# Tile 4 of a hybrid encoder layer: from the stages ahead of the expert gathers into the stages woven between them

## The chip, the core and the metric

One core of a Trainium2 chip runs the whole program. The metric is device microseconds of one execution, the median of several. Five engines work side by side, each in its own order: PE (matmul), DVE (vector), ACT (scalar), POOL (GpSimd, which issues the gathers here) and SP (which issues most other DMAs). Semaphores tie them together.

## The reference, cut to what matters

One layer of a streaming encoder in float32, for a prompt of 1024 tokens (8 tiles of 128) and a sample of 32 tokens (a ninth tile, NT = 8):

```
h   = RMSNorm(x) * (1 + scale1) + shift1
qkv | z | a | b | qB | kB | vB = h @ w_in                # 1024 x 3592
oA  = gated DeltaNet(conv4(qkv), z, a, b)                # state runs from tile to tile; sample has its own
oB  = (softmax(q1 k1) - lambda softmax(q2 k2)) v         # block-causal; sample sees 1024 cached keys
x   = x + gate1 * (concat(oA, oB) @ w_out)
h2  = RMSNorm(x) * (1 + scale2) + shift2
x   = x + gate2 * PEER(h2)      # per token 8 heads x top 16 of 16384 experts: 128 rows of u, 128 of v
y   = RMSNorm(x)
```

PEER (its 128 experts per token) gathers 128 rows of `peer_u` and 128 of `peer_v` for every token, 1024 floats each.

## The kernel before, in words

The program has a front and a stream. The **front** works on tiles 0 to FRONT-1 (five of them), phase after phase: `condition` (modulation vectors), `project` (input projection, convolution, norms; L417 is its matmul), `deltanet` (delta rule; L754 and L767 are products of its level loop) and `attend_first` (attention, output projection and residual of these tiles, with tile 0's routing woven in).

The **stream** runs over 1056 *slots*, 128 per prompt tile and 32 for the sample. In slot c POOL issues two gathers of 128 rows (L1935 from `peer_u`, five buffers; L1938 from `peer_v`, eight buffers). DVE takes the dot of the u rows with h2 (L2107), ACT applies gelu (L2025) and makes a diagonal matrix of the coefficient (L2010), and PE adds the weighted v rows into PSUM (L2060: two matmuls of 512 columns, two passes each in float32, so four instructions). In slots chosen by `EVERY` (`on_dve`) DVE weights the v rows instead (L2089).

Everything else is woven between slots by hand. Every woven step has a place in slots, and `weave` emits, on each engine, the slot work and the steps in the order of their places; PE's slot work runs LAG = 4 slots behind. An engine executes in that order, so a step that waits holds all slot work behind it. The stages are, in order: `Router` for tiles 1 to FRONT-1 (each in 52.5 slots, starting 30.5 slots apart), `Projection` of the later tiles from PROJECT_AT, `Delta` from DELTA_AT, `Attention` from ATTEND_AT, and `Router` for those later tiles from ROUTE_AT, each tile's routing ending at the slot in which its gathers begin (tile t at slot 128 t). Here PROJECT_AT, DELTA_AT, ATTEND_AT, ROUTE_AT are 145, 292, 427, 604, and tiles 5, 6, 7 and the sample go through these stages. The stages reuse each other's SBUF: SP runs through a stage's DMAs to the end, waits for their landing, clears its semaphores and only then increments `entered`, for which the first step of the next stage waits on every engine (L2910).

`Projection` works in *units*: twelve blocks of 128 columns of q, k and v to be convolved, with all tokens of the late tiles as the moving operand (L2382), then one unit per tile and group of 512 columns (z, qB, kB, vB; L2385). `Delta` runs seven levels per tile, four hops of HOP slots each (PE, ACT, PE, DVE), and starts a tile every `apart` slots. `Attention` places one head every `step` slots; offsets within a head are in slots. `HELD` = FRONT routed tiles keep their indices. `in_psum(t)` says whether a tile's h2 is read from PSUM or from SBUF by the dots; `from_router(t)` whether it comes straight from the router.

Of the kernel before, what the change touches and what calls it, by code (L numbers as in the profile page):

```python
# [15 lines left out]
P = 128  # L16
# [22 lines left out]
FRONT = 5  # L39
# [228 lines left out]
def project(nc, g, d):  # L268

    with ExitStack() as ctx, Memory(nc, ctx) as m:  # L270
# [121 lines left out]
        def _(pe):  # L392
# [31 lines left out]
            products(LAST, 0, more=False)  # L424

        @block.vector
        def _(dve):
# [47 lines left out]
def deltanet(nc, g, d):  # L475
# [11 lines left out]
    with ExitStack() as ctx, Memory(nc, ctx) as m:  # L487
# [73 lines left out]
        def iterations(eng, body):  # L561

            body(-1, 1, False, False, True)
            body(0, 0, True, False, True)
            with eng.Fori(0, (LAST - 2) // 2) as j:
                body(2 * j + 1, 1, True, True, True)
                body(2 * j + 2, 0, True, True, True)
            body(LAST - 1, 1, True, True, True)
            body(LAST, 0, True, True, False)
            body(LAST + 1, 1, False, True, False)  # L570
# [47 lines left out]
        def _(pool):  # L618
# [37 lines left out]
            with pool.Fori(0, LAST // 2) as j:  # L656
                levels(2 * j + 1, 1)
                levels(2 * j + 2, 0)

# [313 lines left out]
PROJECT_AT, DELTA_AT, ATTEND_AT, ROUTE_AT = 145, 292, 427, 604  # L973
# [49 lines left out]
class Attention:  # L1023
# [5 lines left out]
    def __init__(self, nc, g, d, m, t0, t1, wout, V, base, step):  # L1029
        self.g, self.d = g, d  # L1030
# [87 lines left out]
    def sync(self, sp, more=()):  # L1118
# [7 lines left out]
        def queries():  # L1126
            for tl in tiles[:-1]:
                yield self.at(H * (tl + 1), -8.8 - self.step)
# [718 lines left out]
def in_psum(t):  # L1847

    return t == 0 or t >= FRONT
# [315 lines left out]
class Projection:  # L2165
# [4 lines left out]
    XB, YB, TB = (2, 3), (4, 5, 2, 3), (6, 7)  # L2170
    BLOCKS, GROUPS, ZED, TAIL = 12, 3, 3, 4
    TAPS = 2 * (CONV_W - 1) * 12

    def __init__(self, nc, g, d, m, t0, base, total, kept):
# [7 lines left out]
        self.cols = self.long + LS  # L2182
        self.wide = self.cols + 2 * (CONV_W - 1)
# [10 lines left out]
        self.cS = m.sb("cS2", [P, 2, P])  # L2194
        self.tails = m.sb("tails", [P, 2, CONV_W - 1, 12])
        self.ends = m.sb("ends", [self.TAPS, P])
        self.sq = m.sb("sqp", [P, n, P])
        self.ss = m.sb("ssp", [P, 2, n])
        self.rs = m.sb("rsp", [P, 2, n])
        names = ("zeroed small_in taps_psum taps_sb normal hT_psum hT_sb y_psum y_sb tapped sum silu t_psum squares mean root rstd normed v_rows "  # L2200
                 "wab_in ends_psum ends_sb out_stored")
# [11 lines left out]
    def stored(self, k):  # L2213

        return max(0, k - self.units.index((5, 0)) + 1)

    def sync(self, sp):
# [9 lines left out]
        def streams():  # L2227
# [7 lines left out]
            sp.wait_ge(s["zeroed"], 2)  # L2235
# [34 lines left out]
    def scalar(self, act):  # L2270
        g, s, n = self.g, self.s, self.n
        PS, long = g["PS"], self.long
# [9 lines left out]
        def products():  # L2282
            for k, (c, i) in enumerate(self.units):
                yield self.at(k, self.step / 2 + 1.5)
                act.wait_ge(s["y_psum"], k + 1)
                y = PS[:, self.YB[k % 4], :]
                if c < self.GROUPS:
# [4 lines left out]
                    act.activation(yT[:, 3:3 + long], y[:, 0:long], ACT.Copy)  # L2292
                    act.activation(yT[:, 6 + long:6 + long + LS], y[:, long:long + LS], ACT.Copy)
                    act.activation(self.tails[:, 0, :, k], y[:, long - 3:long], ACT.Copy)
                    act.activation(self.tails[:, 1, :, k], y[:, long + LS - 3:long + LS], ACT.Copy)
# [10 lines left out]

        def convolved():
            for k in range(self.BLOCKS):
# [7 lines left out]
                act.activation(self.cS[:, k % 2, 0:LS], acc[:, 3 + long:3 + long + LS], ACT.Silu).then_inc(s["silu"], 1)  # L2316
                yield self.at(k, self.step / 2 + 9)
                act.wait_ge(s["t_psum"], k + 1)
                if k < 8:
                    some(act, s["root"], k)  # L2320
                    for i in range(n):
                        last = act.activation(self.sq[:, i, :], bank[:, i * P:(i + 1) * P], ACT.Square, accum_out=self.ss[:, k % 2, i:i + 1])
# [5 lines left out]
                else:  # L2328
                    act.activation(self.rows[:, :, 2, k % 4, :], bank.rearrange("p (t c) -> p t c", t=n), ACT.Copy).then_inc(s["v_rows"], 1)
# [8 lines left out]
    def tensor(self, pe):  # L2338
        g, s, n = self.g, self.s, self.n
        PS, ident = g["PS"], g["ident"]  # L2340
# [18 lines left out]
        def products():  # L2359
            for k, (c, i) in enumerate(self.units):  # L2360
                yield self.at(k)
                bank = PS[:, self.YB[k % 4], :]
                some(pe, s["y_sb"], k - 3)
                if k == 0:
                    pe.wait_ge(s["hT_sb"], n)
                if c == self.TAIL:
# [7 lines left out]
                    continue  # L2374
                order = c if c < self.TAIL else c - 1
# [12 lines left out]
        def back():  # L2388
            for k in range(self.BLOCKS):
# [7 lines left out]
                for i in range(n):  # L2397
                    rows = self.cT[:, k % 2, i * P:(i + 1) * P] if i < n - 1 else self.cS[:, k % 2, :]
                    last = pe.transpose(bank[:, i * P:(i + 1) * P], rows, ident[:, :])
# [10 lines left out]
    def vector(self, dve):  # L2410
# [4 lines left out]
        def start():  # L2415
            yield 0.5
            dve.memset(self.xt[:, n - 1, :], 0.0).then_inc(s["zeroed"], 1)
            dve.memset(self.cS[:, :, :], 0.0).then_inc(s["zeroed"], 1)
# [14 lines left out]
        def convolved():  # L2433
            for k in range(self.BLOCKS):
# [14 lines left out]
                if k < 8:  # L2449
# [7 lines left out]
                    dve.tensor_tensor(self.rows[:, :, k // 4, k % 4, :], PS[:, self.TB[k % 2], :].rearrange("p (t c) -> p t c", t=n),  # L2457
# [682 lines left out]
```

## Time and profile before

| | us |
|---|---|
| median of 3 runs | 4168.43 (4166.49 to 4176.21) |
| the profiled execution: its time | 4169.79 |
| the profiled execution: its span | 4168.1 |
| first dot (slot 0) | 935.8 |
| last dot (slot 1055) | 4136.1 |

The profile has a page and a trace that can be asked for views. A view of stretches has one line per stretch: busy time and instruction count of each engine, the granted TensorE clock as a share of full speed, the mean busy share of the 16 DMA engines, and GB/s. A line of a DVE dot stands for two instructions (the operation and the read of its accumulator), so the count of L2107 in a stretch is twice the number of slots dotted in it.

### The profile page before, as it was taken

How to read it: one execution, taken by the hardware profiler on the slowest of the kernel's cores; microseconds unless marked ns; L12 is line 12 of the kernel's file. 1: busy time of each engine (PE TensorE's matmuls, PEld its weight loads, DVE VectorE, ACT ScalarE, POOL GpSimd, SP SyncE). 2: the span in 40 equal slices, each digit the busy share in tenths (PEclk: the TensorE clock that was granted, in tenths of full speed). 3: DMA queues.
4: the chain of work that ended last, by engine and by line, in shares of the span. 5: the costliest groups of instructions: out<-in, count | busy, mean ns of one | idle time of the engine just before them, and what ended most of it. 6: DMA issues, size and time to landing. Idle time of an engine off the chain costs nothing.

```text
span 4168.1 us, 37298 instructions
## 1 busy us (share of the span) xinstructions
PE 3273.0 (79%) x11175; PEld 1733.6 (42%) x11175; DVE 2560.5 (61%) x5796; ACT 1087.8 (26%) x2875; POOL 2312.6 (55%) x2226
## 2 busy tenths in 40 slices
PE   8797875857998677986898678787689779769766
PEld 1343763635555233432564234343444235225322
DVE  0232643454898877656786577575856855755764
ACT  1122324222222234212232244432121121121111
POOL 0000320014666766767777676667577777777774
PEclk9899887978999888998999799998899999999998
DMA  9422313219999998999999999999899999999997
GB/s 356 168 101 99 112 62 111 71 63 395 327 331 331 364 367 320 408 369 390 353 367 381 392 354 343 351 329 402 293 402 409 393 401 409 401 393 409 407 364 285
DMA packets 388793, 1311.24 MB, mean 315 GB/s; under 512 B 43004, under 2 KB 47412, under 8 KB 387447
## 3 DMA queue, kind: packets, MB, share of 16 engines
q0 software_dynamic: 308224, 1121.23, 70.3%
q1 hardware_dynamic: 70136, 166.03, 10.7%
q10 hardware_dynamic: 10240, 21.66, 1.4%
q8 instruction: 90, 1.47, 0.1%
q14 instruction: 103, 0.84, 0.1%
HBM read 1275.66 MB, written 37.42 MB: 315 GB/s over the span
## 4 chain that ended last, share of the span: by engine, by line
POOL 21%; DMA 19%; PE 18%; DVE 9%; issue 9%; ACT 2%; SPq 0%; DVEq 0%; ACTq 0%; POOLq 0%
DMA ubuf<-in_peer_u,idx 16%; POOL vbuf L1938 11%; PE PS L2060 10%; POOL ubuf L1935 10%; DVE ubuf L2107 4%; PE PS L1704 2%; PE PS L1387 1%; DMA ckeys<-rest_scratch 1%; DMA ubuf<-in_peer_u,idx_s 1%; PE PS L1323 1%; PE PS L2382 1%; ACT diag L2010 0%; DMA out_new_gdn_s<-S 0%; PE PS L1359 0%; DVE ti L1786 0%
## 5 line engine op out<-in xcount | busy, mean ns | idle before, releaser
L2060 PE MATMUL PS<-vbuf,diag 128*128 128x512 f32 x3692 | 1839.8, 638 | 460.6 <-ACT diag L2010 389.2
L1938 POOL DMA_INDIRECT vbuf<-in_peer_v,idx x1024 | 1087.7, 1062 | 580.8 <-PE PS L2060 330.1
L1935 POOL DMA_INDIRECT ubuf<-in_peer_u,idx x1024 | 1075.9, 1051 | 353.6 <-issue 284.8
L2060 PEld LDWEIGHTS PS<-vbuf,diag 128*128 128x128 f32 x3692 | 707.9, 204 | 1348.7 <-issue 763.4
L2107 DVE SCALAR_TENSOR_TENSOR ubuf<-ubuf,PS 128x1024 f32<-128x1024 f32 x544 | 662.9, 1219 | 510.5 <-DMA ubuf<-in_peer_u,idx 450.0
L2107 DVE SCALAR_TENSOR_TENSOR ubuf<-ubuf,h2e 128x1024 f32<-128x1024 f32 x512 | 624.0, 1222 | 370.8 <-DMA ubuf<-in_peer_u,idx 369.4
L2025 ACT ACTIVATE dots<-dots 128x2 f32<-128x2 f32 x528 | 107.2, 203 | 1997.3 <-DVE ubuf L2107 1996.8
L1704 PEld LDWEIGHTS PS<-h2T,wq 128*128 128x128 f32 x2304 | 290.4, 193 | 99.3 <-issue 95.8
L2010 ACT ACTIVATE diag<-ident,dots 128x128 f32<-128x128 f32 x923 | 319.9, 386 | 11.5 <-PE PS L2060 11.3
L1704 PE MATMUL PS<-h2T,wq 128*128 128x128 f32 x2304 | 293.4, 276 | 9.8 <-ACT qhT L1649 7.4
L417 PE MATMUL PS<-w_in_sb,hT 128*128 128x512 f32 (+1 forms) x640 | 253.7, 555 | 4.0 <-DVE hT L437 2.9
L417 PEld LDWEIGHTS PS<-w_in_sb,hT 128*128 128x128 f32 x640 | 116.5, 192 | 138.7 <-issue 137.6
L2089 DVE SCALAR_TENSOR_TENSOR yacc<-vbuf,dots,yacc 128x1024 f32<-128x1024 f32 x129 | 165.8, 1285 | 4.6
L1906 POOL DMA_DIRECT2D g<-modrows_scratch x2 | 1.4, 676 | 298.3 <-POOLq L99 298.3
L621 POOL MEMSET tri<- 128x128 f32 x1 | 0.2, 204 | 286.8 <-POOLq L99 286.8
L1387 PE MATMUL PS<-wout,mT 128*128 128x512 f32 x288 | 141.6, 627 | 14.7 <-ACT mT L1257 13.3
L1323 PE MATMUL PS<-KT,qz 128*128 128x512 f32 (+3 forms) x224 | 104.1, 582 | 18.6 <-DVE sc L1435 15.5
L2385 PE MATMUL PS<-wst,hT 128*128 128x512 f32 x256 | 118.1, 597 | 0.0
L240 PE MATMUL PS<-wada,cS 128*2 128x512 f32 x192 | 91.7, 634 | 18.8 <-DMA wada<-in_w_ada 18.8
L2025 ACT ACT_TABLE_LOAD x81 | 103.9, 1283 | 1.3
L653 POOL TENSOR_TENSOR lb<-bm,lvl 128x512 f32<-128x512 f32 x35 | 51.0, 1492 | 87.4 <-PE PS L754 74.4
L2077 DVE TENSOR_TENSOR dots<-dots,gate 128x2 f32<-128x2 f32 x512 | 81.3, 159 | 28.5 <-ACT dots L2025 28.5
(432 smaller groups left out, 3441.1 us busy)
## 6 DMA issues: line engine op xcount, KB each, us to landing
wada<-in_w_ada SPq DMA_DIRECT2D x12, 2048.0 KB, 12.7
wq<-in_peer_wq SPq DMA_DIRECT2D x12, 2048.0 KB, 31.8
ubuf<-in_peer_u,idx POOLq DMA_INDIRECT x1024, 7.4
vbuf<-in_peer_v,idx POOLq DMA_INDIRECT x1024, 7.4
w_in_sb<-in_w_in ACTq DMA_DIRECT2D x7, 2048.0 KB, 18.2
wst<-in_w_in SPq DMA_DIRECT2D x7, 2048.0 KB, 18.8
sh<-pre_scratch SPq DMA_DIRECT2D x15, 768.0 KB
wout<-in_w_out SPq DMA_DIRECT2D x2, 4096.0 KB, 21.1
```

Of the source, the lines that this page charges most:

```text
L417: last = pe.matmul(PS[:, n % 6, 0:w], hT[:, p, k, :], g["w_in"][:, k, c:c + w], start=(k == 0), stop=(k == DC - 1))
L1323: last = pe.matmul(SK[:, a:a + cw], qz[:, j, :], KT[:, h, c:c + cw], start=True, stop=True)
L1387: last = pe.matmul(PS[:, self.YB, :], mT[:, k, :], self.wout[:, k, c * 512:(c + 1) * 512], start=(k == 0), stop=(k == DC - 1))
L1704: last = pe.matmul(PS[:, self.QBANK[b % len(self.QBANK)], j * P:(j + 1) * P], self.weights(c, n), self.h2T[:, c, :], start=(c == 0), stop= ...
L1935: pool.indirect_dma_start(out=g["ubuf"][:, c % RU, :], out_offset=None, in_=d["peer_u"][0], in_offset=bass.IndirectOffsetOnAxis(ap=at, axi ...
L1938: pool.indirect_dma_start(out=g["vbuf"][:, c % RV_, :], out_offset=None, in_=d["peer_v"][0], in_offset=bass.IndirectOffsetOnAxis(ap=at, ax ...
L2010: act.activation(g["diag"][:, at % DIAGS, :], g["ident"][:, :], ACT.Copy, scale=g["coef"][:, n:n + 1]).then_inc(f["diag"], 1)
L2025: act.activation(g["acts"][:, of], g["dots"][:, of], ACT.Gelu).then_inc(f["gelu"], 1)
L2060: last = pe.matmul(PS[:, h, :], g["diag"][:, (at - 1) % DIAGS, :], g["vbuf"][:, c % RV_, h * 512:(h + 1) * 512], start=(n == 0), stop=(n = ...
L2089: dve.scalar_tensor_tensor(g["yacc"][:, :], rows, by, g["yacc"][:, :], ALU.mult, ALU.add).then_inc(f["summed"], 1)
L2107: dve.scalar_tensor_tensor(g["ubuf"][:, c % RU, :], g["ubuf"][:, c % RU, :], 1.0, h2, ALU.mult, ALU.mult, accum_out=g["dots"][:, lo + n:lo ...
L2385: last = pe.matmul(bank, self.hT[:, j, i * P:(i + 1) * P], self.w[:, order % 2, j, :], start=(j == 0), stop=(j == DC - 1))
```

## The change

FRONT becomes 4: tiles 0 to 3 stay in the front, and tile 4 joins 5, 6, 7 and the sample in the woven stages, which get new places, steps and offsets. The loops of the front that run over pairs of tiles get an unrolled end for the odd count. In `Projection` five tiles make 544 columns, which no longer fit a PSUM bank of 512: each convolved unit takes two banks of 272 columns and the buffering falls from four banks to two pairs; the sample's q, k, v leave the transposes of the blocks and get three units of their own (`SAMPLE`); squares are written over `cT`, which adds a wait for `mean` ahead of the Silu. In `Attention` a factor `pace` scales the offsets of a head. `in_psum` now holds for tile 0 only if its slots end by PROJECT_AT, which they don't.

```diff
-FRONT = 5
+FRONT = 4
...
-PROJECT_AT, DELTA_AT, ATTEND_AT, ROUTE_AT = 145, 292, 427, 604
+PROJECT_AT, DELTA_AT, ATTEND_AT, ROUTE_AT = 115, 222, 335, 478
...
     def at(self, n, off=0):
         late = 2 * self.step if self.t1 > NT and n >= H * (NT - self.t0) else 0
-        return self.base + late + n * self.step + off
+        return self.base + late + n * self.step + off * self.pace
...
     def at_values(self, n, off):
 
-        return self.at(n, 3 * self.step - 5.8 + off)
+        return self.at(n, off - 5.8) + 3 * self.step
...
 def in_psum(t):
 
-    return t == 0 or t >= FRONT
+    return t >= FRONT or number(t + 1, 0) <= PROJECT_AT
...
-    XB, YB, TB = (2, 3), (4, 5, 2, 3), (6, 7)
-    BLOCKS, GROUPS, ZED, TAIL = 12, 3, 3, 4
+    XB, YB, TB = (2, 3), ((4, 5), (2, 3)), (6, 7)
+    BLOCKS, GROUPS, ZED, TAIL, SAMPLE = 12, 3, 3, 4, 8
...
-        self.units += [(self.TAIL, 0)] + [(c, i) for c in (5, 6, 7) for i in range(n)]
+        self.units += [(self.SAMPLE, c) for c in range(3)] + [(self.TAIL, 0)] + [(c, i) for c in (5, 6, 7) for i in range(n)]
         self.base, self.step = base, (total - base - 10) / len(self.units)
...
+        def sample(k, c):
+
+            bank = self.bank(k)
+            yield self.at(k, 1.5)
+            act.wait_ge(s["y_psum"], k + 1)
...
+            for h in range(H):
+                last = act.activation(self.sqs[:, c, h, :], bank[0:LS, h * P:(h + 1) * P], ACT.Square, accum_out=self.sss[:, c, h:h + 1])
...
                 some(act, s["t_psum"], k - 1)
-                if k == 0:
-                    act.wait_ge(s["zeroed"], 2)
+                some(act, s["mean"], min(k - 1, 8))
...
-                bank = PS[:, self.YB[k % 4], :]
-                some(pe, s["y_sb"], k - 3)
+                bank = self.bank(k)
+                some(pe, s["y_sb"], k - 1)
...
                     if c < self.GROUPS:
-                        last = pe.matmul(bank[:, 0:self.cols], self.w[:, order % 2, j, i % 4 * P:(i % 4 + 1) * P], self.hT[:, j, 0:self.cols],
-                                         start=(j == 0), stop=(j == DC - 1))
+                        for x, b in enumerate(self.YB[k % 2]):
+                            last = pe.matmul(PS[:, b, 0:half], self.w[:, order % 2, j, i % 4 * P:(i % 4 + 1) * P], self.hT[:, j, x * half:(x + 1) * half],
+                                             start=(j == 0), stop=(j == DC - 1))
...
-    HOP = 1.2
+    HOP = 0.8
     LEVEL = 4 * HOP
...
-            stage(PROJECT_AT, lambda m: Projection(nc, g, d, m, FRONT, 14, 154, kept))
-            stage(DELTA_AT, lambda m: Delta(nc, g, d, m, FRONT, 15, 21.6, kept))
-        stage(ATTEND_AT, lambda m: Attention(nc, g, d, m, FRONT, NTILES, None, None, 17, 7.0))
+            stage(PROJECT_AT, lambda m: Projection(nc, g, d, m, FRONT, 16, 116, kept))
+            stage(DELTA_AT, lambda m: Delta(nc, g, d, m, FRONT, 14, 14.4, kept))
+        stage(ATTEND_AT, lambda m: Attention(nc, g, d, m, FRONT, NTILES, None, None, 16, 4.7, 0.66))
```

## Rows read from the trace of the kernel before

**Rows 1.** Top of the page: the span.

```profile
span 4168.1 us, 37298 instructions
```

**Rows 2.** Stretches: length, busy us of PE, PEld, DVE, ACT, POOL (instructions), clock, DMA share, GB/s.

```profile
936.00:1325.00 389.00, 335.06 (x1539) 213.30 (x1539) 309.20 (x954) 94.25 (x241) 239.50 (x230) 0.93 0.94 350
936.00:1421.00 485.00, 407.01 (x1766) 249.82 (x1767) 396.17 (x1217) 116.66 (x299) 307.51 (x292) 0.93 0.94 346
1421.00:1895.00 474.00, 375.70 (x920) 175.01 (x919) 319.20 (x550) 134.29 (x391) 326.47 (x297) 0.89 0.97 368
1895.00:2294.00 399.00, 335.59 (x1330) 193.04 (x1329) 286.21 (x576) 119.52 (x311) 307.93 (x276) 0.94 0.99 374
2294.00:2879.00 585.00, 445.40 (x1293) 216.67 (x1294) 394.92 (x687) 218.10 (x502) 402.06 (x359) 0.90 0.95 358
2879.00:3025.00 146.00, 97.93 (x415) 59.84 (x415) 108.42 (x308) 27.64 (x67) 80.06 (x71) 0.80 0.87 326
3025.00:4136.00 1111.00, 879.46 (x2550) 416.34 (x2548) 697.86 (x1694) 222.32 (x700) 812.82 (x848) 0.96 1.01 399
```

**Rows 3.** Chain of waits, 936 to 1421 us, shares by line.

```profile
by line: PE PS L2060 20.5%; DMA ubuf<-in_peer_u,idx 17.1%; PE PS L1704 16.4%; DVE ubuf L2107 9.3%; POOL vbuf L1938 6.1%; POOL ubuf L1935 4.7%; issue 4.2%; DVE ti L1786 2.6%; DVE tv L1779 2.0%; PE PS L1690 1.8%; DVE scr L1774 1.8%; DVE scr L
```

**Rows 4.** Lines L417, L754: durations ns min/median/max, first and last start us.

```profile
L417 PE MATMUL PS<-w_in_sb,hT x640: 173/592/1192, 138.3 to 395.7; 128*128 128x512 f32 x140, 128*128 128x8 f32 x20
...
L754 PE MATMUL PS<-ident,lb x40: 275/275/580, 438.1 to 557.5; 128*128 128x128 f32 x40
```

**Rows 5.** Stretch from tile 4's first scores to the front's end.

```profile
816.80:917.00 100.20, 66.19 (x200) 38.92 (x200) 70.25 (x199) 22.53 (x61) 0.00 (x0) 0.74 0.07 23
```

**Rows 6.** DVE by line there: busy us, mean ns, idle before and releaser.

```profile
L1441 DVE TENSOR_REDUCE mx<-sc 128x2 f32<-128x1280 f32 x4 | 5.9, 1474 | 0.0
L1430 DVE TENSOR_SCALAR sc<-PS,cfar 128x384 f32<-128x384 f32 x8 | 4.9, 606 | 2.8 <-PE PS L1323 2.8
...
L1435 DVE SCALAR_TENSOR_TENSOR sc<-PS,bias 128x256 f32<-128x256 f32 x8 | 3.3, 413 | 0.0
...
L1493 DVE TENSOR_TENSOR yat<-PS,g 128x512 f32<-128x512 f32 x4 | 2.7, 683 | 17.8 <-PE PS L1387 17.8
```

**Rows 7.** Chain of waits in order of time: start us, us, what.

```profile
1552.90 2.81 PE PS L2382 x8
...
2841.37 3.43 PE PS L1387 x8
...
2923.08 6.25 PE PS L1704 x56
```

**Rows 8.** Stretches, dots L2107 alone: length, DVE busy (instructions), clock, DMA share, GB/s.

```profile
1421.00:1467.00 46.00, 15.32 (x25) 0.80 1.03 400
1467.00:1652.00 185.00, 66.22 (x110) 0.86 0.90 336
1652.00:1895.00 243.00, 98.70 (x160) 0.92 1.00 387
2294.00:2362.00 68.00, 21.39 (x35) 0.78 0.99 397
2580.00:2780.00 200.00, 70.81 (x116) 0.93 0.92 341
```

**Rows 9.** Instructions in time around `entered` of Attention (SP, then DVE).

```profile
2279.69 0.32 SPq L2544 DMA_DIRECT2D oa_scratch<-oat  x1
...
2300.07 0.35 SPq L1100 DMA_DIRECT2D qk_rows<-rest_scratch  x1
...
2300.11 0.27 DVE L1170 MEMSET qz<- 128x256 f32 x1 [7.93 <-SPq L2910]
```

**Rows 10.** Waits, 1940 to 2280 us: total us, times, longest.

```profile
PEld PS L2719 <- DVE lb L2873: 19.8, 13, 3.2
```

**Rows 11.** Stretches, tile ubuf alone: length, DVE busy, POOL busy (instructions), clock, DMA.

```profile
1000.00:1363.00 363.00, 136.73 (x224) 112.91 (x110) 0.97 0.92 335
1363.00:1418.00 55.00, 19.71 (x33) 19.96 (x17) 0.84 0.94 337
```

More of the change, by code:

```diff
@@ L423, in _ @@
                 products(2 * j + 1, 1)
-            products(LAST, 0, more=False)
+            for t in range(LAST // 2 * 2, LAST):
+                products(t, t % 2)
+            products(LAST, LAST % 2, more=False)
         @block.vector
@@ L470, in _ @@
                     l2norm(t)
+            for t in range(LAST // 2 * 2, LAST):
+                modulate(t + 1, (t + 1) % 2)
+                conv(t)
+                l2norm(t)
             conv(LAST)
@@ L564, in iterations @@
             body(0, 0, True, False, True)
[L565 to L570, printed above, removed]
+            for t in range(1, LAST + 2):
+                body(t, t % 2, t <= LAST, True, t < LAST)
         block = m.block()
@@ L658, in _ @@
                 levels(2 * j + 2, 0)
+            for t in range(LAST // 2 * 2 + 1, LAST + 1):
+                levels(t, t % 2)
         @block.scalar
@@ L2283, in products @@
             for k, (c, i) in enumerate(self.units):
+                if c == self.SAMPLE:
+                    yield from sample(k, i)
+                    continue
                 yield self.at(k, self.step / 2 + 1.5)
                 act.wait_ge(s["y_psum"], k + 1)
-                y = PS[:, self.YB[k % 4], :]
+                y, y2 = (PS[:, b, :] for b in self.YB[k % 2])
                 if c < self.GROUPS:
@@ L2320, in convolved @@
                     some(act, s["root"], k)
-                    for i in range(n):
-                        last = act.activation(self.sq[:, i, :], bank[:, i * P:(i + 1) * P], ACT.Square, accum_out=self.ss[:, k % 2, i:i + 1])
+                    for i in range(n - 1):
+                        last = act.activation(self.cT[:, k % 2, i * P:(i + 1) * P], bank[:, i * P:(i + 1) * P], ACT.Square, accum_out=self.ss[:, k % 2, i:i + 1])
                     last.then_inc(s["squares"], 1)
@@ L2328, in convolved @@
                 else:
[L2329 removed]
+                    act.activation(self.rows[:, 0:n - 1, 2, k % 4, :], bank[:, 0:long].rearrange("p (t c) -> p t c", t=n - 1), ACT.Copy).then_inc(s["v_rows"], 1)
         def ends():
@@ L2374, in products @@
                     continue
+                if c == self.SAMPLE:
+                    pe.wait_ge(s["silu"], 4 * i + 4)
+                    for h in range(H):
+                        last = pe.transpose(bank[0:LS, h * P:(h + 1) * P], self.cS[:, 4 * i + h, :], ident[:, :])
+                    last.then_inc(s["y_psum"], 1)
+                    continue
                 order = c if c < self.TAIL else c - 1
@@ L2396, in back @@
                 bank = PS[:, self.TB[k % 2], :]
-                for i in range(n):
-                    rows = self.cT[:, k % 2, i * P:(i + 1) * P] if i < n - 1 else self.cS[:, k % 2, :]
-                    last = pe.transpose(bank[:, i * P:(i + 1) * P], rows, ident[:, :])
+                for i in range(n - 1):
+                    last = pe.transpose(bank[:, i * P:(i + 1) * P], self.cT[:, k % 2, i * P:(i + 1) * P], ident[:, :])
                 last.then_inc(s["t_psum"], 1)
@@ L2456, in convolved, with sample @@
                     dve.wait_ge(s["rstd"], k + 1)
-                    dve.tensor_tensor(self.rows[:, :, k // 4, k % 4, :], PS[:, self.TB[k % 2], :].rearrange("p (t c) -> p t c", t=n),
-                                      bc(self.rs[:, k % 2, :].unsqueeze(2), [P, n, P]), ALU.mult).then_inc(s["normed"], 1)
-        return [start(), tiles(), convolved()]
+                    dve.tensor_tensor(self.rows[:, 0:n - 1, k // 4, k % 4, :], PS[:, self.TB[k % 2], 0:self.long].rearrange("p (t c) -> p t c", t=n - 1),
+                                      bc(self.rs[:, k % 2, :].unsqueeze(2), [P, n - 1, P]), ALU.mult).then_inc(s["normed"], 1)
+        def sample():
+            for c in range(2):
+                k = self.units.index((self.SAMPLE, c))
+                yield self.at(k, 2)
+                dve.wait_ge(s["s_squares"], c + 1)
+                dve.tensor_scalar(self.sss[:, c, :], self.sss[:, c, :], EPS, None, ALU.add).then_inc(s["s_mean"], 1)
+                yield self.at(k, 3)
+                dve.wait_ge(s["s_root"], c + 1)
+                dve.reciprocal(self.rss[:, c, :], self.rss[:, c, :]).then_inc(s["s_rstd"], 1)
+        return [start(), tiles(), convolved(), sample()]
 class Delta:
```

57 lines of the change are left out of this document (37 added, 20 removed).

## The prediction, made before the changed kernel was run

> **What bounds the kernel now.** I read the top of the page first: the profiled execution has a span of 4168.1 us [rows 1], with 1.7 us around it (its time is 4169.79 us, and the median of the runs shown is 1.4 us lower). Then I cut the span into stretches at the first dots (L2107) of certain slots [rows 2]. Before slot 0, which is dotted at 936 us, nothing is gathered, and one tile after the other goes through projection, delta rule and attention. From slot 640, at 3025 us, only gathers, their arithmetic and one routing per tile are left: 416 slots (3 tiles of 128 and 32 for the sample) take 1111 us, 2.67 us each, at 399 GB/s and a DMA share of 1.01. One slot gathers 2 x 128 rows of 4 KB, 1.049 MB, which is 2.63 us at 399 GB/s. So a bare slot is bound by DMA, and I take 2.63 us as its floor. Every stretch between 936 and 3025 us is dearer: 2089 us for 640 slots, where 640 x 2.63 = 1683 us would do. The 406 us over the floor are what the woven work costs now.
>
> Next I asked what sets those stretches. In slots 0 to 145, where four tiles are routed, the chain of waits is shared among weighting on PE, gathers in flight, routing on PE and dots on DVE [rows 3]: no single resource. I compare demands there. Four passes of a weighting, 429 ns each (8 passes in 3.43 us [rows 7]), are 1.72 us per slot; a routing has 256 passes of L1704 at 112 ns (56 in 6.25 us [rows 7]) and some 5 us more, 34 us. PE's demand is 145 x 1.72 + 4 x 34 = 385 us; DMA's is 346 GB/s x 485 us / 399 = 421 us; DVE is busy 396 us [rows 2]. The stretch takes 485 us, **1.15 times its largest demand**. I use that ratio where PE, DVE and DMA are about equally loaded. Where DMA leads clearly it is lower: the delta stretch has 374 x 399 / 399 = 374 us of DMA against 313 us on PE (135 slots of which 120 on PE, and 4 x 26.8 us: 112 products of 128 columns a tile, two passes each, and 2 us) and takes 399 us, 1.07 [rows 2]. The z, q, k and v units of the projection have 80 slots and 4 weight blocks of 2.1 MB, 210 + 21 us of DMA, and take 243 us, 1.05 [rows 8].
>
> **The front: what the change removes.** Projection: 640 passes for five tiles start between 138.3 and 395.7 us [rows 4], 51.5 us a tile, with nothing beside them: 51.5 us go. Delta rule: level 0 of the five tiles starts between 438.1 and 557.5 us [rows 4], four intervals of 30 us: 30 us go. Attention and tile 0's routing share the end: from tile 4's first scores to the last residual row lie 100.2 us with DVE busy 70.25 us [rows 5]. Tile 4's part of that is 5.9 + 4.9 + 3.3 us of score reads and maxima, a residual like the 2.7 us of L1493 (half of two operations) [rows 6], and for mixing, output copies and norms an estimate of 7 us: 24 us. What stays is 46.4 us of routing and of tile 3's end. The 17.8 us that DVE waits for tile 4's output product [rows 6] go too; of the other 12 us idle some stay. I take 52 us for what stays, so 48 us go (42 to 54). Sum: **129.5 us, bounds 120 to 136**. The unrolled loops cost instructions only; I give them nothing, since PE's passes hide the other engines there.
>
> **The woven stages: what the change adds.** I go through the new slots, each stretch against its demand.
>
> (a) Slots 0 to 115 take 389 us now [rows 2]. From slot 95.5 on tile 4's routing goes, about 20 of its 52 slots, some 9 us; tile 0's dots read h2 from SBUF instead of PSUM, for which I add 5 us. 385 us, bounds 372 to 400.
>
> For that 5 us the trace has two rows: issuing a gather of the first table takes 112.91 / 110 = 1.03 us while tile 0 is dotted from PSUM, 19.96 / 17 = 1.17 us while tile 1 is dotted from SBUF [rows 11]. With POOL on the path it would be 0.148 us x 2 x 115 = 34 us; POOL has 11% of the chain here [rows 3], hence 5. The Trainium skill ("SBUF — State Buffer", section "Who interferes with whom") says that a DVE instruction with two SBUF inputs contends with a GpSimd instruction that reads SBUF, and that the loser waits for the whole instruction. That rule speaks against this edit, and the two rows agree with it in sign; taken as the bound it is the third rival below.
>
> (b) Slots 115 to 222, projection of five tiles in 36 units 2.5 slots apart (29 units, 4.48 slots apart, before). The first 16 slots I price as the first 12.5 now, 46 us [rows 8]: 3.6 us each, 57 us. A convolved unit has 16 passes of 416 columns at 351 ns now (8 in 2.81 us [rows 7]); it gets 32 of 272, 229 ns by columns, 7.3 us. With 2.5 slots (half of them weighted on DVE) at 0.55 x 1.72 and four transposes it needs 10.1 us of PE; DVE, with four taps over 547 columns, is near 9 us. So PE leads, where DMA led before (185 us for 55 slots [rows 8], 1.15 times its 145 + 16 us for gathers and three weight blocks). Twelve units x 10.1 x 1.15 = 139 us. The 20 other units need 16 x 0.429 + 2.4 = 9.2 us each, times 1.05: 193 us. Eleven slots with little beside them, 2.8 us each: 31 us. Sum 420 us for 107 slots (now 474 for 147); bounds 401 to 448.
>
> (c) Slots 222 to 335, delta rule: PE 101 x 1.72 + 5 x 26.8 = 308 us, DMA 113 x 2.63 + 21 = 318 us, DVE 278 (it is busy 286 us for 135 slots and four tiles now: 1.4 us a slot, 24 us a tile). Balanced, so 318 x 1.15 = 366 us; 1.07 would be 339. With 10 us for the handover from the projection (units end two slots before DVE's first gate; six before): 376 us, bounds 339 to 395.
>
> (d) Slots 335 to 478, attention. Dense heads (tiles 6 to 8) take 200 us for 58 slots now [rows 8], 24.1 us per 7-slot head, for 19.8 us of PE (9.3 weighting; 10.5 scores, values, transposes and a quarter of the output product). At 4.7 slots a head PE needs 16.7 us, DMA 12.4: 12 x 16.7 x 1.15 = 230 us; tiles 4 and 5, with 14.3 and 15.1 us, 4 x 29.4 x 1.15 = 135 us. The start costs 3.9 us a slot now (68 us for 17.5 [rows 8]); 16 slots less one key block's round trip, 58 us. The pause before the sample's heads, 9.4 slots, 27 us; the last 24 slots 66 us. The handover: SP's last delta stores go out at 2279.7 us and its first attention load at 2300.1; DVE, three slots behind, stood 7.93 us [rows 9]. The new numbers leave no slot between, so it stands up to 20.4 us: 12 us more. Sum 528 us (now 585 for 177 slots); bounds 482 to 565.
>
> (e) Tile 4's routing before slot 512 has 29 slots, tile 5's had 31. That stretch takes 146 us for 36 slots [rows 2], set by the wait for SP, 8.4 MB of weights and the routing itself; two slots fewer: 141 us, bounds 130 to 155. The route's DMAs queue behind the stage's last stores on SP as before.
>
> (f) Slots 512 to 640 become bare slots with one routing: 128 x 2.64 = 338 us.
>
> Sum: 385 + 420 + 376 + 528 + 141 + 338 = 2188 us against 2089: **the stream grows by 99 us**. From slot 640 on nothing changes. 4169.8 - 129.5 + 99 = 4139 us, and 1.4 us less for the median: **4138 us**.
>
> **Rivals.** *Light weave*: tile 4's work falls into idle time, and the denser stages keep the ratio of the emptier ones, 1.06. Then (a) to (f) are 380 + 409 + 344 + 494 + 138 + 338 = 2103 us, 14 us more than now, and the time is 4053 us. For it: PE's granted clock is 0.92 to 0.96 where PE is fed steadily and 0.86 in the convolved units, where it stands more [rows 2, 8], so a busier PE may lose less. Against it: 1.15 and 1.22 are what the stretches with several loaded engines show.
>
> *Slots too short for the hops* (slower): the numbers give a hop of the delta levels 0.8 slots instead of 1.2, a head's offsets two thirds, a convolved unit 2.5 slots instead of 4.5. The engines run in order, so a consumer that comes too early stops its engine with all slot work behind it: PE already waits 19.8 us in 13 pieces for the delta levels' DVE [rows 10], and the dense heads run at 1.22 of PE's demand. If the balanced stretches take 1.25 of it, (b) grows by 12, (c) by 32 and (d) by 32 us: 4214 us. It decides from 1.21, where 43 us more are lost.
>
> *Shared port*: if POOL paces tile 0, the rest of the 34 us is paid: 4167 us, no change. Against it: 2.67 us a slot is what two issues at 1.03 us and their gaps need, and these slots take 3.4 us.
>
> **How the numbers follow.** Forecast 0.44 (4105 to 4175), light weave 0.26 (4020 to 4105), too-short slots 0.22 (4185 to 4260), shared port 0.08. A measurement tells 0.3%, 12.5 us, from no change. The forecast's part under 4156 is 0.34 and the rest 0.10: faster 0.34 + 0.26 = 0.60, same 0.10 + 0.08 = 0.18, slower 0.22. The range 4065 to 4205 cuts about a tenth from the light case and a tenth from the slow one.
>
> **What would show it.** The first dot comes near 806 us instead of 936. Slot 115 comes 385 us after it, slots 115 to 222 take 420 us with PE the engine that is never idle for long in the convolved units, 222 to 335 take 376, 335 to 478 take 528, and DVE stands about 20 us at the start of attention. The forecast is wrong if the stretches' sum up to slot 640 is within 20 us of 2089 (light weave), or if PE's idle time behind DVE and ACT in the delta and attention stretches exceeds a quarter of them (too-short slots).

## The result: 1% slower, and where the time went

The changed kernel takes 4215.5 us (median of 7 runs, 4206.8 to 4217.6) against 4170.8 us for the kernel before on the same chip: ratio 1.0105, 95% interval 1.0091 to 1.0120. It is slower; forecast were 4138 us and faster, with 4065 to 4205 as the range. The rows below are of its profiled execution, which took 4219.8 us.

Page of the kernel after, top line; then its front: the first line asks for all instructions of line 417 (the projection) and of 758 (level products; 754 before), with the start of the first and the last one, to be held against [rows 4]:

```profile
span 4218.0 us, 37674 instructions
...
L417 PE MATMUL PS<-w_in_sb,hT x512: 173/592/1222, 137.9 to 342.6; 128*128 128x512 f32 x150, 128*128 128x8 f32 x21
...
L758 PE MATMUL PS<-ident,lb x32: 275/275/377, 384.6 to 474.3; 128*128 128x128 f32 x32
```

The first dot comes at 795.1 us instead of 935.8: the front saves **140.7 us**. The projection ends 53 us earlier, and the last level 0 starts 83 us earlier (474.3 against 557.5), so the delta rule saves 30; the other 58 us are attention and routing.

The stream after, cut at the slots of the prediction (columns as in [rows 2]; slots 0, 115, 131, 145, 161, 181, 222, 335, 478, 512, 640):

```profile
795.00:1179.00 384.00, 317.11 (x1342) 192.81 (x1342) 302.69 (x923) 86.20 (x227) 275.62 (x226) 0.91 0.94 345
1179.00:1237.00 58.00, 35.39 (x93) 17.90 (x92) 41.43 (x89) 9.80 (x23) 39.80 (x36) 0.79 1.03 400
1237.00:1302.00 65.00, 59.78 (x216) 41.20 (x215) 30.35 (x54) 22.55 (x83) 32.20 (x29) 0.95 0.85 304
1302.00:1419.00 117.00, 79.79 (x264) 56.52 (x262) 53.86 (x93) 49.52 (x150) 33.14 (x34) 0.80 0.48 162
1419.00:1498.00 79.00, 64.10 (x181) 32.64 (x181) 49.52 (x82) 42.08 (x90) 45.61 (x43) 0.94 0.86 307
1498.00:1647.00 149.00, 149.00 (x380) 71.74 (x381) 77.99 (x124) 17.73 (x57) 92.42 (x79) 0.95 0.92 327
1647.00:2035.00 388.00, 321.86 (x1476) 202.49 (x1474) 278.69 (x574) 124.26 (x306) 258.52 (x235) 0.93 0.92 335
2035.00:2578.00 543.00, 426.21 (x1328) 215.57 (x1329) 362.23 (x633) 224.76 (x505) 318.07 (x286) 0.92 0.86 314
2578.00:2729.00 151.00, 98.30 (x413) 59.76 (x412) 108.25 (x308) 28.01 (x67) 74.74 (x68) 0.81 0.83 311
2729.00:3070.00 341.00, 279.67 (x809) 133.84 (x808) 218.74 (x538) 68.53 (x217) 251.80 (x260) 0.94 1.01 399
```

| part | slots | forecast us | after us | miss |
|---|---|---|---|---|
| front | | -129.5 | -140.7 | -11 |
| (a) | 0 to 115 | 385 | 384 | -1 |
| (b) projection | 115 to 222 | 420 | 468 | **+48** |
| (c) delta rule | 222 to 335 | 376 | 388 | +12 |
| (d) attention | 335 to 478 | 528 | 543 | +15 |
| (e) tile 4's routing | 478 to 512 | 141 | 151 | +10 |
| (f) | 512 to 640 | 338 | 341 | +3 |

The misses add up to 76 us, and 4139 + 76 = 4215; the other 4 us of the profiled 4219.8 come after slot 640, on which nothing was changed. The odd line is the fourth, slots 145 to 161: 117 us for 16 slots, 7.3 us each, where **no engine is busy for more than 80 us**, the 16 DMA engines have a share of 0.48, and PE's granted clock is 0.80. Neither throughput nor gathers set this stretch. The waits there (total us, times, longest), and the chain of waits by line, as the view prints it:

```profile
POOL vbuf L1942 <- PE PS L2064: 85.2, 9, 13.6
DVE ssp L2491 <- ACT cT L2356: 68.6, 7, 12.0
ACT yT L2306 <- PE PS L2423: 46.1, 6, 9.1
...
PE PS L2439 <- ACT cS L2350: 37.1, 6, 8.3
ACT cT L2349 <- DVE accT L2487: 19.4, 6, 4.4
...
by line: PE PS L2423 26.0%; DVE accT L2487 12.3%; issue 11.5%; PE PS L2064 8.8%; DVE ubuf L2111 6.6%; ACT cT L2356 5.9%; PE PS L2439 5.7%; DVE yacc L2093 5.5%; ACT L2029 4.7%; DVE accT L2482 2.6%; ACT yT L2307 1.9%; ACT cS L2350 1.1%; ACT L
```

DVE waits for ACT's squares, ACT for PE's product, PE for ACT's Silu, ACT for DVE's taps: a ring. One block of it in time (start us, us, instruction, idle before it and what ended that):

```profile
1310.53 0.63 ACT L2349 ACTIVATE cT<-accT 128x512 f32<-128x512 f32 x1 [2.56 <-DVE accT L2487]
...
1311.33 1.11 PE L2439 MATMUL PS<-ident,cT 128*128 128x128 f32 x4 [5.78 <-ACT cS L2350]
...
1312.24 3.36 PE L2423 MATMUL PS<-hT,wst 128*128 128x272 f32 x8
...
1317.15 5.66 PE L2423 MATMUL PS<-hT,wst 128*128 128x272 f32 x24
...
1319.18 0.40 ACT L2306 ACTIVATE yT<-PS 128x272 f32<-128x272 f32 x1 [7.90 <-PE PS L2423]
...
1320.10 0.31 ACT L2356 ACTIVATE cT<-PS 128x128 f32<-128x128 f32 x1
...
1321.31 0.20 DVE L2491 TENSOR_SCALAR ssp<-ssp 128x4 f32<-128x4 f32 x1 [9.67 <-ACT cT L2356]
...
1324.40 0.20 ACT L2361 ACTIVATE rsp<-ssp 128x4 f32<-128x4 f32 x1
...
1326.71 0.69 DVE L2496 TENSOR_TENSOR rows_kept<-PS,rsp 128x512 f32<-128x512 f32 x1
1327.32 0.50 DVE L2482 TENSOR_SCALAR accT<-yT,taps 128x547 f32<-128x547 f32 x1
1327.85 2.44 DVE L2487 SCALAR_TENSOR_TENSOR accT<-yT,taps,accT 128x547 f32<-128x547 f32 x3
1330.32 0.63 ACT L2349 ACTIVATE cT<-accT 128x512 f32<-128x512 f32 x1 [4.42 <-DVE accT L2487]
```

From Silu to Silu 19.8 us pass (1310.53 to 1330.32), and the engines take turns: Silu, PE's transposes and the product of a later block, ACT's copy of that product, the squares, mean, root, norm, and only then (1327.32) DVE's taps of the *next* block. Three table loads of ACT, 1.28 us each, stand in this block too, between its squares and the next Silu. A unit has 2.5 slots, so the taps of block k+1 have an earlier place than the norm of block k: 2.5 (k+1) + 4.45 = 2.5 k + 6.95, against 2.5 k + 11.45 for the mean and 2.5 k + 13.25 for the norm. But `weave` orders steps of *different* generators only. In `convolved` the taps and the norm of all blocks are one generator on DVE, and the Silu and the squares are one on ACT, so the taps of block k+1 start only when block k is through.

### The profile page after: what moved, and what is told of

It reads as the page before. It is cut to its first block, busy times and chain, and to the rows that moved or that the text cites. A ratio compares the mean times of both kernels' runs of the same rounds, so it can differ in the third digit from the quotient of the medians.

```text
span 4218.0 us, 37674 instructions
## 1 busy us (share of the span) xinstructions
PE 3319.4 (79%) x11455; PEld 1785.2 (42%) x11455; DVE 2515.7 (60%) x5767; ACT 1102.2 (26%) x2919; POOL 2304.9 (55%) x2218
## 3 DMA queue, kind: packets, MB, share of 16 engines
q1 hardware_dynamic: 69032, 160.25, 10.2%
## 4 chain that ended last, share of the span: by engine, by line
PE 24%; DMA 18%; POOL 15%; DVE 12%; issue 8%; ACT 3%; SPq 1%; DVEq 0%; ACTq 0%; POOLq 0%
DMA ubuf<-in_peer_u,idx 15%; PE PS L2064 11%; POOL vbuf L1942 8%; POOL ubuf L1939 7%; DVE ubuf L2111 5%; PE PS L2426 3%; PE PS L2423 2%; PE PS L1708 2%; PE PS L1391 1%; DMA wq<-in_peer_wq 1%; PE PS L1327 1%; DMA ubuf<-in_peer_u,idx_s 1%; PE PS L1363 1%; ACT sc L1223 1%; PE PS L2782 1%
## 5 line engine op out<-in xcount | busy, mean ns | idle before, releaser
L2064 PE MATMUL PS<-vbuf,diag 128*128 128x512 f32 x3820 | 1887.3, 634 | 445.3 <-ACT diag L2014 385.0
L2064 PEld LDWEIGHTS PS<-vbuf,diag 128*128 128x128 f32 x3820 | 725.9, 202 | 1335.5 <-issue 758.4
L2014 ACT ACTIVATE diag<-ident,dots 128x128 f32<-128x128 f32 x955 | 329.1, 387 | 5.1 <-PE PS L2064 4.7
L417 PE MATMUL PS<-w_in_sb,hT 128*128 128x512 f32 (+1 forms) x512 | 201.9, 553 | 3.7 <-DVE hT L439 2.7
L2426 PE MATMUL PS<-wst,hT 128*128 128x512 f32 x320 | 142.3, 593 | 0.0
L417 PEld LDWEIGHTS PS<-w_in_sb,hT 128*128 128x128 f32 x512 | 92.9, 191 | 110.8 <-issue 107.7
L2093 DVE SCALAR_TENSOR_TENSOR yacc<-vbuf,dots,yacc 128x1024 f32<-128x1024 f32 x97 | 124.6, 1285 | 3.5
L2423 PE MATMUL PS<-hT,wst 128*128 128x272 f32 x384 | 104.2, 428 | 0.0
```

The lines of the kernel that those rows point to most:

```text
L417: last = pe.matmul(PS[:, n % 6, 0:w], hT[:, p, k, :], g["w_in"][:, k, c:c + w], start=(k == 0), stop=(k == DC - 1))
L2014: act.activation(g["diag"][:, at % DIAGS, :], g["ident"][:, :], ACT.Copy, scale=g["coef"][:, n:n + 1]).then_inc(f["diag"], 1)
L2064: last = pe.matmul(PS[:, h, :], g["diag"][:, (at - 1) % DIAGS, :], g["vbuf"][:, c % RV_, h * 512:(h + 1) * 512], start=(n == 0), stop=(n = ...
L2423: last = pe.matmul(PS[:, b, 0:half], self.w[:, order % 2, j, i % 4 * P:(i % 4 + 1) * P], self.hT[:, j, x * half:(x + 1) * half], start=(j ...
L2426: last = pe.matmul(bank, self.hT[:, j, i * P:(i + 1) * P], self.w[:, order % 2, j, :], start=(j == 0), stop=(j == DC - 1))
```

## The experiments

**Cut the ring.** Theory: this serial ring sets the projection. Rival: the work does (more and smaller PE passes, table loads, copies). The edit, for the kernel after (e1) and for the kernel before (e2), moves no instruction from one engine to another and adds none to the source (e1's trace has three of ACT's table loads more than that of the kernel after, 210 for 207). The main lines for DVE, and the new head on ACT:

```diff
-        def convolved():
+        def taps():
             for k in range(self.BLOCKS):
                 yT, acc, p = self.yT[:, k % 3, :], self.acc[:, k % 2, :], self.step / 2
...
+        def normalised():
+            for k in range(self.BLOCKS):
+                p = self.step / 2
                 if k < 8:
                     yield self.at(k, p + 10.2)
                     dve.wait_ge(s["squares"], k + 1)
...
+        def squares():
+            for k in range(self.BLOCKS):
+                bank = PS[:, self.TB[k % 2], :]
                 yield self.at(k, self.step / 2 + 9)
                 act.wait_ge(s["t_psum"], k + 1)
```

> The kernel after, with two generators of Projection cut in two: on DVE the taps of a block and its normalisation, on ACT the Silu of a block and its squares and root. Each half is then emitted by its own place, where before the normalisation of block k always stood ahead of the taps of block k+1 and the squares and root of block k ahead of the Silu of block k+1, whatever their places. Same instructions, same sizes. Theory (a serial chain from block to block through DVE, ACT, PE, ACT, DVE): the slots 131 to 161 fall from 182 us to 140 to 150, a block from about 18.5 us to 11 or 12, PE's idle time there behind ACT from some 40 us to under 15, and the whole time falls by 30 to 45 us, to about 4175. Rival (work: PE passes of 272 columns at a low clock, ACT's many small copies, weight loads): order changes nothing, slots 131 to 161 stay at 175 us or more, total within 10 us of 4215.

Measured: **4147.0 us**, ratio 0.994 to the kernel before (0.9928 to 0.9952), 68 us under the kernel after. Slots 131 to 161 take 122 us instead of 182, slots 161 to 181 71 instead of 79, all others within 3 us of the kernel after. The stretch of slots 145 to 161, its waits, and its chain by line:

```profile
1293.00:1358.00 65.00, 65.00 (x272) 48.88 (x271) 53.89 (x95) 51.70 (x151) 36.85 (x35) 1.00 0.89 314
...
ACT yT L2306 <- PE PS L2427: 11.6, 6, 3.7
DVE ssp L2499 <- ACT cT L2360: 11.4, 6, 2.6
...
by line: PE PS L2427 74.8%; PE PS L2064 21.1%; PE PS L2443 4.7%
```

The chain is now PE alone; in the kernel after PE had 40% of it (26.0 for L2423, 8.8 for L2064, 5.7 for L2439), DVE's taps 15%. The gain in this stretch, 52 us, has two parts: PE's idle time of 37 us is gone (117 less 79.8, then 65 less 65.0), and nearly the same work (272 instructions, 264 before the cut) keeps PE busy for 65.0 us instead of 79.8. The second part is the clock: at a granted 1.00 (2.4 GHz) four transposes take 0.60 us in e1. In the kernel after, behind the 5.8 us wait shown above, the granted clock over them is 0.50 (1.2 GHz; 1311.0 to 1312.3 us): they took 1.11 us, and the eight passes after them 3.36 us, 420 ns each, where the 24 that follow take 236 ns each at a granted 1.00. That is 1.9 us lost in this block; at that rate the 6.4 blocks of the stretch lose some 12 of the 15 us. The clock had fallen to its lower level in the wait. The Trainium skill ("TensorE: Matmul & The Clock Gate", section "HAM oscillation — how this bites in real kernels") states that idle gaps of PE throttle the work behind them; the trace agrees (0.50 behind the 5.8 us wait). The rival falls: passes, copies and table loads are all still there. I had expected the waits back (30 to 45 us), not the clock with them.

Neither of the two cuts, DVE's or ACT's, was run alone, so their shares in the gain are open.

> The kernel before with the same two cuts. Its blocks have the same chain, one tile shorter, but 4.48 slots a block, of which the gathers alone fill 12 us. Theory: the chain was nearly hidden; the 185 us of its first 55 slots fall by 0 to 15 us, the whole by 0 to 15 us. Rival (work): no change. If it falls by more than 15 us, the chain was a bound of the kernel before as well, and the change made it worse rather than new.

Measured: 4138.4 us, ratio 0.9918 (0.9905 to 0.9930), 35 us under the kernel before (4173.1 beside it). The ring had cost the kernel before too; 15 us was the most I expected. Its convolved blocks before the cut and after it:

```profile
1534.00:1609.00 75.00, 55.96 (x136) 27.52 (x134) 50.51 (x91) 35.88 (x119) 45.16 (x40) 0.84 0.87 319
...
1533.00:1592.00 59.00, 49.35 (x131) 23.79 (x130) 49.58 (x90) 37.70 (x114) 43.46 (x42) 0.94 1.02 395
```

The same 20 slots take 75 us and 59 us, and only in the second do the gathers run full (395 GB/s, DMA share 1.02). Slots 158 to 213, the 55 of [rows 8] with 161 us of demand, take 187 us from dot to dot before and 159 in e2. So the 1.15 that I read off this stretch was no ratio of balanced engines but a ring partly hidden by gathers; the other 1.15, of slots 0 to 145 [rows 2], is not touched by this. From slot 145 to 218 the cut gives 27 us. Most of the rest lies in slots 292 to 427 (407 us before, 397 in e2), which the edit leaves alone; why is open.

**The port shared by DVE and GpSimd.** The kernel before with `in_psum` reduced to `t >= FRONT`:

> The kernel before, with tile 0's dots reading h2 from SBUF instead of PSUM, as the kernel after does; nothing else. Rival of the shared port: slots 0 to 115 grow by up to 34 us, the whole by 20 to 34 us. Theory: POOL is not on the path there, slots 0 to 115 within 5 us of 389, the whole within 8 us of the kernel before.

Measured: 4177.0 us, ratio 1.0007 (0.9998 to 1.0016). POOL's issues of the u rows before (first line, 934 to 1318 us) and with the edit:

```profile
L1935 POOL DMA_INDIRECT ubuf<-in_peer_u,idx x114 | 117.4, 1030 | 42.7 <-issue 29.0 <-DVE ubuf L2107 13.7
...
L1935 POOL DMA_INDIRECT ubuf<-in_peer_u,idx x111 | 139.5, 1257 | 40.4 <-issue 32.0 <-DVE ubuf L2107 8.4
```

An issue grows from 1.03 to 1.26 us, more than the 1.17 of [rows 11], and the stretch from slot 0 to slot 115 by 4 us (391 us; 386 to 388 in the profiles of the kernel before, e2, e8, e9 and e10). The cost exists, but hardly on the path, and the whole time shows no difference clear of noise. The rows agree in sign with the rule that I weighed in the prediction (the Trainium skill, "SBUF — State Buffer", section "Who interferes with whom"); they do not show who blocked whom. The rival that took it as the bound falls.

**Is PE's throughput the bound of the denser stretches?** e5, e6 and e7 are e1 with other slots weighted on DVE:

```diff
-EVERY = ((PROJECT_AT, DELTA_AT, 2), (DELTA_AT, ATTEND_AT, 8), (ATTEND_AT, NSLOT * FRONT, 4))
+EVERY = ((PROJECT_AT, 181, 2), (181, DELTA_AT, 1), (DELTA_AT, ATTEND_AT, 8), (ATTEND_AT, ROUTE_AT, 2), (ROUTE_AT, NSLOT * FRONT, 4))
```

e6 has 4 for the delta stretch and 3 for the attention; e7 changes the projection's part alone.

> The kernel after in the order by place (both cuts of e1), and with more rows weighted on DVE where e1's profile shows PE busy and the gathers not full: every slot from 181 to 222 (was every second), every second from 335 to 478 (was every fourth). Theory: with the chain gone, PE's throughput bounds these stretches (busy 149 of 149 us in slots 181 to 222, DMA share 0.9; 176 of 208 us in 380 to 427, DMA share 0.78). 21 weightings of 1.72 us less in the first: 15 us off, since the gathers soon bound it; 36 less in the second, 62 us of PE: 20 to 30 us off. Total 4100 to 4115. Rival (hops and waits bound the attention, not PE): the first gain alone, total 4130 or more; or DVE, on the path of the scores, is slowed by its 46 us of added work and the attention stretch grows.

> As e5, but every third slot in the attention stretch and every fourth in the delta stretch (was every eighth). Theory: of e5's gain in slots 335 to 478 about half, 10 to 15 us; in the delta stretch, where PE is busy 320 of 386 us and the DMA share is 0.92, 14 weightings less, 24 us of PE, give 5 to 12 us. Total 4105 to 4125. Rival (the hops bound the delta stretch, DVE is on them): it grows by up to 18 us, the added DVE work.

> The kernel after in the order by place, and every slot from 181 to 222 weighted on DVE (was every second): the one part of e5 that gained. Theory: slots 181 to 222 take 129 us as in e5 (149 in e1), slots 335 to 478 take 540 as in e1 (548 in e5), the total is 20 us below e1: 4127. Rival (e5's gain lay elsewhere or is noise): total within 6 us of e1.

Measured: e5 4132.8 us, ratio 0.9907 (0.9887 to 0.9927); e6 4135.3, 0.9908 (0.9887 to 0.9929); e7 4130.0, 0.990 (0.9878 to 0.9922). In all three slots 181 to 222 fall from 149 us to 129 to 133: PE was the bound of the z, q, k and v units once the ring was cut. Their row in e1 and in e5:

```profile
1429.00:1578.00 149.00, 149.00 (x383) 72.54 (x384) 77.87 (x123) 17.50 (x57) 89.91 (x78) 0.95 0.90 326
...
1432.00:1561.00 129.00, 122.36 (x313) 59.24 (x312) 101.58 (x143) 11.73 (x36) 88.87 (x82) 0.93 0.97 380
```

The attention gains nothing. Slots 335 to 478 take 548 us in e5, 540 in e6 and in e1, although PE has 36 weightings less in e5; the delta stretch takes 382 to 386 in all. I had expected 20 to 30 us from the attention in e5, 10 to 15 in e6, and 5 to 12 from the delta stretch in e6, which gave 1 (385 us for 386); the totals of e5 and e6 miss their ranges by 18 and 10 us. PE's throughput alone is the bound of neither stretch; that the work added on DVE took a gain back is not ruled out.

> The kernel before in the order by place, with the same edit in its z, q, k and v units: every slot from 218 to 292 weighted on DVE, but 255 (was every second). The gathers bound that stretch (DMA share 1.01), so by theory no change: 219 us for slots 218 to 292, total within 6 us of 4138. Rival (PE, busy 195 of 219 us, sets the pace): up to 20 us less.

Measured: 4146.1 us, ratio 0.9932 (0.9905 to 0.9960), 8 us over e2 where at most 6 were forecast. Slots 218 to 292 in e2 and in e8:

```profile
1644.00:1863.00 219.00, 194.76 (x464) 88.73 (x463) 138.14 (x224) 41.14 (x109) 156.51 (x148) 0.92 1.01 394
...
1648.00:1873.00 225.00, 137.06 (x344) 64.20 (x342) 175.67 (x255) 32.01 (x78) 169.39 (x150) 0.81 1.00 382
```

PE has 58 us less to do and the stretch does not get shorter: PE is not its bound in the kernel before. The DMA share stays at 1.00, which fits gathers as the bound, as the forecast had it.

**What packing costs by itself.** Two runs pack the later stages of the kernel before (by place) as the kernel after packs them (e9 takes over `pace` and its uses too), with nothing moved in:

```diff
-        stage(ATTEND_AT, lambda m: Attention(nc, g, d, m, FRONT, NTILES, None, None, 17, 7.0))
+        stage(ATTEND_AT, lambda m: Attention(nc, g, d, m, FRONT, NTILES, None, None, 17, 4.7, 0.66))
```

```diff
-    HOP = 1.2
+    HOP = 0.8
...
-            stage(DELTA_AT, lambda m: Delta(nc, g, d, m, FRONT, 15, 21.6, kept))
+            stage(DELTA_AT, lambda m: Delta(nc, g, d, m, FRONT, 14, 14.4, kept))
```

> The kernel before in the order by place, its attention of four tiles packed as the kernel after packs it: 4.7 slots a head instead of 7.0, offsets times 0.66; nothing moves in, so the last 50 slots or so up to 604 are left bare. It prices density by itself. If only the throughput of engines counts (the light weave), work is conserved and slots 427 to 604 take 575 us as now. If a head's chain from engine to engine sets its time (20.8 us a dense head at 4.7 slots in the kernel after, 12.4 us of gathers): the dense heads cost what they cost there, and the bare slots at 2.65 us win nothing back: 610 to 625 us, the total 4175 to 4190.

> The kernel before in the order by place, its delta stretch packed as in the kernel after: hops of 0.8 slots instead of 1.2, a tile every 14.4 slots instead of 21.6; the slots saved are left bare. If work is conserved, slots 292 to 427 take 397 us as now. If the hops set the pace at 3.42 us a slot, as in the kernel after: some 92 slots at 3.42 and 43 at 2.67, 430 us, the total 4170.

Measured: e9 4194.9 us, ratio 1.0057 (1.0037 to 1.0078); e10 4154.2, 0.9956 (0.9942 to 0.9971). The attention stretch (slots 427 to 604) and the routing behind it in e2 and e9, then the delta stretch (292 to 427) in e2 and e10:

```profile
2260.00:2835.00 575.00, 450.19 (x1290) 219.06 (x1291) 391.98 (x681) 217.63 (x499) 398.51 (x355) 0.90 0.95 357
2835.00:2986.00 151.00, 98.69 (x418) 60.17 (x417) 110.93 (x313) 28.43 (x70) 81.18 (x72) 0.81 0.87 327
...
2265.00:2905.00 640.00, 456.93 (x1289) 220.52 (x1290) 393.71 (x681) 204.97 (x489) 380.00 (x353) 0.88 0.90 337
2905.00:3043.00 138.00, 95.02 (x420) 59.12 (x419) 110.15 (x312) 27.99 (x70) 76.53 (x72) 0.85 0.78 275
...
1863.00:2260.00 397.00, 334.34 (x1331) 193.64 (x1329) 287.95 (x582) 119.81 (x311) 303.16 (x278) 0.93 1.00 380
...
1861.00:2283.00 422.00, 338.58 (x1332) 191.50 (x1332) 287.73 (x582) 119.40 (x311) 304.90 (x277) 0.93 0.97 364
```

Nearly the same instructions and busy times (PE 457 us for 450, ACT 205 for 218), and 65 us more for the packed attention, more than the 35 to 50 I expected; 13 us come back in the routing, which starts with the attention long done. Packing the delta stretch costs 25 us, of 33 expected. The whole times grow by 57 and 16 us over e2.

**Which wait in the attention?** In e7 two waits of the attention's own steps stand out in slots 335 to 478: PE's for DVE to drain score banks, and ACT's copy of the next head's query for PE's score product. Edits on e7: a second buffer for the query (e12), and with it a later place for PE's second score product (e11):

```diff
-        self.qz = m.sb("qz", [P, 2, P])
+        self.deep = 2 if t0 else 1
+        self.qz = m.sb("qz", [P, self.deep, 2, P])
...
-                some(act, s["scores"], 2 * n)
+                some(act, s["scores"], 2 * (n + 1 - self.deep))
...
-                    yield self.at(n, -2 + 3.1 * j if K > 512 else -2 + j)
+                    yield self.at(n, -2 + (4.2 if self.t0 else 3.1) * j if K > 512 else -2 + j)
```

(The last pair belongs to e11 alone; the uses of the buffer take the index `n % self.deep`.)

> e7 with two edits in the attention of the woven tiles. The zero-padded query of a head gets a second buffer, so that ACT's copy for head n+1 no longer waits for the second score product of head n; and PE's second score product of a dense head is placed 4.2 instead of 3.1 units (of 0.66 slots) after the first. In e7 PE reaches it 0.07 slots after DVE's place for draining the first product, and waits up to 8.8 us for that drain with all its slot work behind it (20.9 us in four pieces in slots 380 to 427). Theory (a consumer placed too early stops its engine): that wait falls under 8 us, ACT's wait for the score products under half, slots 335 to 478 fall from 544 us to 515 to 530, the total to 4102 to 4116. Rival (the loss is spread over all hops, or is PE's work): under 6 us.

> e7 with the second query buffer alone, the places unchanged. If ACT's wait for the score products is what costs, it takes all of the gain of the run with both edits; by the theory PE's too early second product costs, and this run gains under 6 us.

Measured: e11 4122.0 us, ratio 0.9879 (0.9860 to 0.9899); e12 **4116.9 us**, 0.9861 (0.9842 to 0.9880). Slots 335 to 478 take 543, 534 and 525 us in e7, e11 and e12. The two waits in e7, then PE's in e11 and in e12, and the stretch in e7 and in e12:

```profile
ACT qz L1210 <- PE PS L1327: 87.7, 18, 7.6
...
PEld PS L1327 <- DVE sc L1439: 52.0, 12, 8.8
...
PEld PS L1328 <- DVE sc L1440: 8.5, 3, 5.9
...
PEld PS L1328 <- DVE sc L1440: 50.5, 12, 8.7
...
1948.00:2491.00 543.00, 428.66 (x1328) 217.53 (x1329) 361.12 (x630) 224.52 (x505) 316.87 (x285) 0.91 0.85 313
...
1952.00:2477.00 525.00, 423.54 (x1329) 218.19 (x1330) 361.69 (x633) 223.37 (x505) 319.61 (x285) 0.92 0.88 324
```

My theory fell. The later place took PE's wait from 52 to 8.5 us, and e11 gained 8 us; e12, in which that wait stands as it was, gained 13. The 5 us between them are within the spread of four runs each, so no gain of the later place is seen; e11 shows it together with the second buffer only. ACT's wait of 87.7 us for the score products is gone in both runs, and the second buffer that took it away gives the gain. ACT's idle time in the stretch fell by 17 us only (319 to 302): its waits for dots and for other products of the attention grew. e12 is the best version found, 1.4% under the kernel before. The second buffer was not tried in the kernel before.

## Why the prediction was wrong, point by point

**What bounds the kernel.** Right for the bare slots and for the z, q, k and v units before. Wrong for the convolved units: I took their 185 us for 161 us of DMA as one more stretch at 1.15 of its largest demand. It was the ring, as e2 shows.

**The front.** 140.7 us for 129.5, above the upper bound of 136. Projection and delta rule were right to 2 us; attention and routing gave 58 us for 48, so less stayed of the end than the 52 us I left there; which part of it went is open.

**(a)** Right, 384 us for 385, and e3's 4 us agree with the 5 for h2 from SBUF. The 389 us that I started from were cut two slots late; slot 115 is dotted 387 us after slot 0 in the kernel before.

**(b)** The step that failed, and enough alone to turn the sign. "Twelve units x 10.1 x 1.15 = 139 us" came out as 182 (slots 131 to 161), 43 of the 48 us that (b) missed. 10.1 us of PE per unit was right (122 us for the 30 slots of 12 units in e1 is 10.2), but it is a demand, and the kernel gave the blocks no way to overlap. The Silu-to-Silu period of 19.8 us in slots 145 to 161 is twice the demand. I had asked which engine is fullest, and not which steps of block k+1 may be *issued* before block k is done. Without the ring (b) takes 399.5 us, 20 under my sum. So the ring cost 68 us, more than the miss of 48. That e1's 4147 us lie within 9 of the forecast is partly luck: 20 us too much in (b) and 14 too little saved in the front make up for some 35 too few in (c) to (f).

**(c) and (d)** 12 and 15 us short, within their bounds. PE stays below 0.85 of both stretches, and e9 and e10 point to why: packing the hops costs time that no busy share shows, 65 and 25 us for the four tiles of the kernel before. DVE's wait at the handover was 18.6 us, where 20 was forecast.

**(e)** 10 us short: I counted slots only; in e9, where the attention ends long before, the like stretch takes 13 us less.

**The rivals.** *Too-short slots* named 4214 us and the result is 4215, but its places were wrong: it put 12, 32 and 32 us on (b), (c) and (d), and they came out 48, 12 and 15 over. Its mechanism, an engine held in order by a step that comes too early, is the one seen, but inside one stage and through the order of a generator, not through the length of the slots: e1 has the same places. The sign I had named for this rival did not come: PE stands 66 of 388 us in (c) and 117 of 543 in (d) in all, under a quarter of each. For (c) and (d) it is right in part: tighter hops do cost (e9, e10). *Light weave* is wrong: density has a price (e9, e10). *Shared port* is wrong on the time (e3).

**And the move itself?** By place, with tile 4 in the front 4138 us (e2), with tile 4 woven 4147 (e1): about even. The front saves 143 us in e1 and the slots to 640 grow by 153. Packing accounts for some 76 of these if e9 and e10 add up (65 - 13 + 24), which leaves 77 us for tile 4's own work: beside the gathers it costs about half of what it costs ahead of them, and packing takes the gain back. By their whole times e9 and e10 add 57 and 16 us, 73 together, so the sum is near either way. That this split adds up is argued, not shown. That e12 ends at 4117 us does not settle the move either, since e2's attention had no like edit. What stays open is what the packed attention's remaining excess is made of, and whether tiles 6, 7 and the sample, which are not dotted before slot 768, could be attended later.

## What to carry to other kernels

Where no engine and no queue is full, as in slots 145 to 161 here, a chain may set the stretch: look for a ring among the waits, and read from the code which steps of the next item may be issued before the last one is done. Places in a schedule bind only where the emitter really sorts by them; two phases of a pipelined loop written as one generator are serial, whatever their places say. Before work is packed more tightly, run the packing alone: here it cost about as much as the moved tile's own work, by a split that is argued.

## What the runs showed of the hardware

The waits of the ring halved PE's granted clock for the work right behind them (0.50 after a wait of 5.8 us in the kernel after): 420 ns a pass of 272 columns instead of 236. Without the ring 37 us of idle time went, and with them 15 us of busy time, most of it the clock's. And when most of a wait of PE went (e11, 52 to 8.5 us), no gain of it was seen, while the buffer that ended a wait of ACT (e12), which is busy for 225 of 543 us there, was worth 18 us of that stretch and 13 of the whole: here neither the busy share of an engine nor the length of a wait told what the wait cost.
